# An opening in four quarters of the features instead of two halves, with fillers ahead of the norm's sum and a filter transform in two spectra instead of three

## The chip, the cores and the metric

The kernel runs on one core of a Trainium2 chip. Its time is the device time of one execution in microseconds; lower is better. One core has a TensorE for matrix products (the profile lists its matmuls as PE and its weight loads as PEld), a VectorE (DVE), a ScalarE (ACT), a GpSimd (POOL) and a SyncE (SP), which here only issues transfers. Matmuls add up in eight banks of PSUM; everything else lies in SBUF.

## The reference

The kernel computes two layers of a trunk for 128 context tokens and 128 latent tokens, with 1024 features, all in float32. What matters for the change is the start of a layer:

```python
mod = jax.nn.silu(cond) @ p['w_ada'] + p['b_ada']
sh1, sc1, g1, sh2, sc2, g2 = jnp.split(mod, 6, axis=-1)
h = rms_norm(x, p['norm1']) * (1 + sc1) + sh1
qa, ka, va, hy, qr, kr, vr, gr = jnp.split(h @ p['w_in'], split_points(), axis=-1)
...
def hyena_mixer(u, conv_w, conv_b, f_w1, f_b1, f_w2, f_b2, f_w3, skip):
    uc = short_conv(u, conv_w, conv_b)
    x0, x1, v = jnp.split(uc, 3, axis=-1)
    filt = hyena_filter(L, f_w1, f_b1, f_w2, f_b2, f_w3)
    return x0 * long_conv(v * x1, filt, skip)
```

`hyena_filter` is a small network with two sines that gives a filter of two taps' tables for 512 channels, scaled by a decay and divided by the sum of its magnitudes; `long_conv` multiplies the spectra of filter and signal (a real transform of length 256) and goes back. Attention, retention, the merge and a mixture of 16 experts follow; the change leaves them as they are.

## The kernel before

Tokens stand in columns: `h` holds 8 feature tiles of 128 partitions by 256 columns (128 context, 128 latent). The input projection is a row of units; a unit is 256 of its output features, with one weight piece of 1 MB and 16 matmuls of 128x256, two for each of the 8 feature tiles. Each engine has its own program in a fixed order, and the engines meet at semaphores. SP fetches the weights in the order of a plan (`weight_plan`), into slots that TensorE frees; POOL issues the transfers of parameters and constants.

A layer begins with the norm's sum (`norm_sum`: the squares of `x` times ones), from which VectorE and ScalarE make the reciprocal root, `rmsi`. VectorE scales the tiles (`norm_scale`), and both shift them, ScalarE the context columns and VectorE the latent ones (`norm_shift`). In layer 0 the scale and shift come from the conditioning product: `ada` multiplies the condition by a piece of `w_ada`, ScalarE copies the sums (`mod_rows`), TensorE turns them (`ada_turn`), VectorE adds the bias (`mod_add`). In layer 1 they are ready long before.

Layer 0 opens in two halves of the features: `ada(0, 0)` gives shift and scale of tiles 0 to 3, and `first_units_of_first` runs units 0 to 3 over these four tiles; within them stands `ada(0, 1)`, and then units 0 to 3 run over tiles 4 to 7. The transfers follow the same split: first the conditioning pieces of the first half and the first halves of the four units' weights, then the conditioning pieces of the second half, then the second halves of the weights. `spin` puts 16 fillers (ones times ones) between the norm's sum and the first conditioning product.

Between the units stand the steps of the filter (`filter_step`): 0 and 1 are the sines' products, 2 the taps, 3 the sum of their magnitudes, 4 the filter's spectra. The spectra are three pairs of matmuls, real part, imaginary part and a copy of the real part with another row 0. ScalarE copies them to SBUF once unit 3 has come out (`filt`), and starts the `decay_tables`, tables of retention's decay made by ScalarE and VectorE together, behind them.

For units 2 to 7 VectorE runs the short convolution on what the unit gives (lines 1819, into `uc_zt_dsum`), with one or more chunks of the next conditioning product between (`make_parts`, line 1903). At u equal to 3 it makes its part of the decay tables. After unit 7's convolution it multiplies two of the results to z (line 1811, 128x1024). TensorE transposes z (`z_transpose`, line 1009) right behind unit 7, goes on with unit 8, and transforms z later.

## Time and profile before

| what | value |
|---|---|
| time, median of 3 runs | 1124.31 us (1124.25 to 1126.82) |
| profiled execution: time, span | 1125.91 us, 1124.1 us |
| TensorE matmuls busy | 1084.1 us, 96% of the span |
| TensorE weight loads busy | 766.9 us, 68% |
| VectorE busy | 537.3 us, 48% |
| ScalarE busy | 210.3 us, 19% |
| GpSimd busy | 41.4 us, 4% |
| transfers | 351.38 MB, mean 313 GB/s |

The span runs from the first to the last instruction that the profiler saw; the execution's time is 1.8 us longer. Weight loads run beside matmuls, so their shares don't add. A float32 matmul of the program shows as two instructions in the trace.

### The profile page before, as it was taken

To read this page: it belongs to the slowest core of one execution; us is meant where nothing else is said; L and a number is where in the kernel's file an instruction comes from. 1 tells how busy PE (TensorE), PEld (TensorE's weight loads), DVE (VectorE), ACT (ScalarE), POOL (GpSimd) and SP (SyncE) were. 2 spreads that over 40 slices of the span, in tenths; PEclk is the share of its full clock that TensorE was granted. 3 is DMA by queue.
4 is the path that set the end of the run, shared out by engine and by line. 5 is a ranking of instruction groups with operands and counts; after the bars stand their busy time and mean duration, and the time that the engine had idled before them with its cause. 6 is when DMAs were issued, how large, how long until landed. Compare 5 with 4: busy or idle time off the path is not lost.

```text
span 1124.1 us, 15636 instructions
## 1 busy us (share of the span) xinstructions
PE 1084.1 (96%) x6000; PEld 766.9 (68%) x6000; DVE 537.3 (48%) x1175; ACT 210.3 (19%) x446; POOL 41.4 (4%) x84
## 2 busy tenths in 40 slices
PE   6999999999999999999899999999999999999995
PEld 5778888888887445454358888888888854454433
DVE  2378887677855411121063887656643461111103
ACT  3341012232012100111033311132310310000001
POOL 0001110000000000000000112000000000000000
PEclk9999999999999999999999999999999999999999
DMA  9757865675598899999985397466457889999993
GB/s 379 306 208 278 310 252 211 257 300 201 204 415 341 341 422 421 421 420 420 419 341 206 134 345 270 164 267 262 173 220 257 327 355 405 421 421 421 419 421 147
DMA packets 58383, 351.38 MB, mean 313 GB/s; under 512 B 7248, under 2 KB 7424, under 8 KB 23232
## 3 DMA queue, kind: packets, MB, share of 16 engines
q1 hardware_dynamic: 54144, 337.75, 75.5%
q0 software_dynamic: 4160, 12.58, 3.0%
q8 instruction: 50, 0.82, 0.3%
q14 instruction: 29, 0.24, 0.1%
HBM read 346.08 MB, written 2.65 MB: 310 GB/s over the span
## 4 chain that ended last, share of the span: by engine, by line
PE 87%; DMA 6%; DVE 3%; ACT 2%; issue 1%; SPq 0%; DVEq 0%; ACTq 0%
PE bank L947 27%; PE bank L1263 16%; PE bank L1133 7%; PE bank L1290 7%; PE bank L942 5%; PE bank L1154 5%; PE bank L1246 4%; DMA lent<-in_experts 4%; PE bank L1311 3%; PE bank L958 3%; DMA ring<-in_experts 2%; PE bank L931 1%; PE bank L871 1%; PE bank L1078 1%; PE bank L1016 1%
## 5 line engine op out<-in xcount | busy, mean ns | idle before, releaser
L947 PE MATMUL bank<-h,ring 128*128 128x256 f32 x1472 | 324.8, 380 | 0.0
L947 PEld LDWEIGHTS bank<-h,ring 128*128 128x128 f32 x1472 | 277.4, 190 | 40.5 <-issue 3.7
L1903 DVE SCALAR_TENSOR_TENSOR ring<-ring 128x1024 f32<-128x1024 f32 x160 | 189.6, 1223 | 16.8 <-DMA ring<-in_mod_weights 7.3
L1263 PE MATMUL bank<-ring,gates 128*32 128x512 f32 (+2 forms) x560 | 119.7, 593 | 2.4 <-ACTq L1767 2.0
L1263 PE MATMUL bank<-lent,gates 128*32 128x512 f32 (+2 forms) x456 | 115.7, 610 | 4.5 <-DMA lent<-in_experts 3.8
L1263 PEld LDWEIGHTS bank<-ring,gates 128*32 128x32 f32 (+2 forms) x560 | 35.4, 120 | 57.0 <-issue 54.5
L1263 PEld LDWEIGHTS bank<-lent,gates 128*32 128x32 f32 (+2 forms) x456 | 34.9, 127 | 54.6 <-issue 53.5
L2417 DVE COPY uc_zt_dsum<-bank 128x512 f32<-128x512 f32 x14 | 9.7, 692 | 107.4 <-PE bank L1290 107.4
L1133 PE MATMUL bank<-lent,ring 128*128 128x256 f32 x256 | 56.4, 380 | 0.0
L942 PE MATMUL bank<-ring,h 128*128 128x256 f32 x256 | 56.2, 379 | 0.0
L1311 PEld LDWEIGHTS bank<-gates,uc_zt_dsum 128*128 128x128 f32 x224 | 41.4, 190 | 21.1 <-issue 16.1
L1311 PE MATMUL bank<-gates,uc_zt_dsum 128*128 128x256 f32 x224 | 52.3, 385 | 3.4 <-DVE uc_zt_dsum L2417 1.8
L1154 PE MATMUL bank<-uc_zt_dsum,ring 128*128 128x256 f32 x256 | 55.6, 379 | 0.0
L1290 PE MATMUL bank<-ring,gates 128*32 128x512 f32 (+2 forms) x272 | 53.7, 594 | 1.5 <-issue 1.2
L1246 PE MATMUL bank<-uc_zt_dsum,gates 128*128 128x128 f32 x448 | 54.7, 281 | 0.4 <-DVE uc_zt_dsum L1811 0.4
L1246 PEld LDWEIGHTS bank<-uc_zt_dsum,gates 128*128 128x128 f32 x448 | 52.9, 197 | 2.4 <-issue 1.6
L1819 DVE SCALAR_TENSOR_TENSOR gates<-gates,bank 128x512 f32<-128x512 f32 x14 | 9.6, 687 | 92.9 <-issue 75.4
L1154 PEld LDWEIGHTS bank<-uc_zt_dsum,ring 128*128 128x128 f32 x256 | 48.6, 190 | 6.6
L1133 PEld LDWEIGHTS bank<-lent,ring 128*128 128x128 f32 x256 | 48.5, 190 | 6.5
L942 PEld LDWEIGHTS bank<-ring,h 128*128 128x128 f32 x256 | 48.2, 190 | 6.3
L1290 PE MATMUL bank<-lent,gates 128*32 128x512 f32 (+2 forms) x184 | 47.2, 594 | 0.0
L1811 DVE TENSOR_TENSOR gates<-gates,bank 128x512 f32<-128x512 f32 x14 | 9.6, 688 | 78.1 <-PE bank L1263 78.1
(287 smaller groups left out, 1207.0 us busy)
## 6 DMA issues: line engine op xcount, KB each, us to landing
ring<-in_weights SPq DMA_DIRECT2D x84, 1024.0 KB, 7.8
ring<-in_experts SPq DMA_DIRECT2D x84, 1024.0 KB, 15.4
lent<-in_experts SPq DMA_DIRECT2D x66, 1024.0 KB, 15.4
ring<-in_mod_weights SPq DMA_DIRECT2D x80, 512.0 KB, 4.8
h<-in_experts SPq DMA_DIRECT2D x10, 1024.0 KB, 18.7
uc_zt_dsum<-in_experts SPq DMA_DIRECT2D x9, 1024.0 KB, 18.4
par_rinv_condT<-in_experts SPq DMA_DIRECT2D x6, 1024.0 KB, 13.7
va_vr<-in_experts SPq DMA_DIRECT2D x6, 1024.0 KB, 10.6
```

The lines of the kernel that those rows point to most:

```text
L871: last = pe.matmul(bank[b][32 * j:32 * j + 32, 0:256], condT[:, k, :], w[:, 4 * (k % 2) + j, :], start=(k == 0), stop=(k == KT - 1), skip_ ...
L931: last = pe.matmul(bank[4][:, 0:TOK], ones[:, :], h[:, k, :], start=(k == 0), stop=(k == KT - 1))
L942: last = pe.matmul(bank[b][:, g * 256:(g + 1) * 256], h[:, k, g_cols(g)], w[:, k, :], start=(k == 0), stop=(k == KT - 1))
L947: last = pe.matmul(bank[b][:, c * TOK:(c + 1) * TOK], w[:, k, c * P:(c + 1) * P], h[:, k, :], start=(k == 0), stop=(k == KT - 1))
L958: last = pe.matmul(bank[u][:, c * TOK:(c + 1) * TOK], w[:, k, c * P:(c + 1) * P], h[:, k, :], start=(k == 0 and c == 0), stop=(k == KT - 1 ...
L1133: last = pe.matmul(bank[b][:, c * TOK:(c + 1) * TOK], w[:, k, d * P:(d + 1) * P], src[:, k, :], start=(k == 0), stop=(k == 3))
L1154: last = pe.matmul(out[c], w[:, k, c * P:(c + 1) * P], merged[:, k, :], start=(k == 0), stop=(k == KT - 1))
L1246: last = pe.matmul(bank[4 + half][:, c * P:(c + 1) * P], htok[:, g, k * P:(k + 1) * P], pick[p % 2][:, g, :], start=(g == 0), stop=(g == 1))
L1263: last = pe.matmul(bank[b][rows, :], hgat[:, 4 * half + f, rows], w[j][:, f, :], start=(half == 1 and f == 0), stop=(half == 0 and f == 3) ...
L1290: last = pe.matmul(bank[5 - half][rows, :], actT[p % 2][:, f, rows], w[j][:, f, :], start=(f == 0), stop=(f == 3), skip_group_check=True)
L1311: last = pe.matmul(bank[dt // 2][:, (dt % 2) * TOK:(dt % 2 + 1) * TOK], ysb[:, dt * P:(dt + 1) * P], matrix, start=(fresh and dt % 2 == 0) ...
L1903: last = dve.scalar_tensor_tensor(out, w, 0.5, cond_wide[:, c, :], ALU.mult, ALU.mult, accum_out=mod_all[:, of, row, c:c + 1])
```

## The change

The opening goes through four quarters of the features, two tiles each: `ada(0, q)` takes one quarter of the old width twice as often (two pieces of 1 MB for each quarter, where each half had four), and units 0 to 3 run over two tiles four times. The weights of these units come in four transfers each. VectorE scales tiles 0 and 1 alone before the first shift. The fillers, 14 instead of 16, stand ahead of the norm's sum. The filter's spectra are two pairs of matmuls: the copy of the real part with another row 0 is now put together by ScalarE's copies, four in place of three, one of them of a single row. In layer 0 the spectra stand behind unit 4, in layer 1 where they were, between the norm's sum and the first units. In both layers the copies and the decay tables now stand at u equal to 4, one unit later.

The first place is TensorE at its start. `h,ones` is the norm's sum, `ones` the fillers, `par_rinv_condT` the condition and `cst` the identity of a transpose; `h,ring` and `h,lent` are units over two weight buffers, 16 matmuls in a whole unit; `64x128` are steps of the filter. Before:

```order
L931 MATMUL bank<-h,ones 128x256 x8
L859 MATMUL bank<-ones 128x128 x16
L871 MATMUL bank<-ring,par_rinv_condT 32x256 x32
L883 MATMUL bank<-cst,par_rinv_condT 128x128 x2
L958 MATMUL bank<-h,ring 128x256 x8
L895 MATMUL bank<-cst,par_rinv_condT 64x128
L958 MATMUL bank<-h,lent 128x256 x8
L900 MATMUL bank<-sm,par_rinv_condT 64x128
L958 MATMUL bank<-h,lent 128x256 x8
L871 MATMUL bank<-ring,par_rinv_condT 32x256 x32
```

After:

```order
L852 MATMUL bank<-ones 128x128 x14
L921 MATMUL bank<-h,ones 128x256 x8
L864 MATMUL bank<-ring,par_rinv_condT 32x128 x32
L875 MATMUL bank<-cst,par_rinv_condT 128x128
L948 MATMUL bank<-h,ring 128x256 x8
L864 MATMUL bank<-lent,par_rinv_condT 32x128 x32
L948 MATMUL bank<-h,ring 128x256 x4
L875 MATMUL bank<-cst,par_rinv_condT 128x128
L948 MATMUL bank<-h,lent 128x256 x4
L948 MATMUL bank<-h,ring 128x256 x4
L885 MATMUL bank<-cst,par_rinv_condT 64x128
```

The fillers went ahead of the sum, a conditioning product has rows of 128 columns where it had 256, with one turn and not two, and units 0 to 3 stand in pieces of four matmuls with a conditioning product in each round.

The second place is TensorE from the taps to the first transposes of z (`cst,uc_zt_dsum`). `par_rinv_condT,sm` are the taps, `va_vr,ones` their sum, `va_vr,cst` the spectra. Before:

```order
L909 MATMUL bank<-par_rinv_condT,sm 128x512 x2
L958 MATMUL bank<-h,lent 128x256 x8
L915 MATMUL bank<-va_vr,ones 128x512 x2
L958 MATMUL bank<-h,lent 128x256 x16
L922 MATMUL bank<-va_vr,cst 128x512
L923 MATMUL bank<-va_vr,cst 128x512
L922 MATMUL bank<-va_vr,cst 128x512
L923 MATMUL bank<-va_vr,cst 128x512
L922 MATMUL bank<-va_vr,cst 128x512
L923 MATMUL bank<-va_vr,cst 128x512
L947 MATMUL bank<-h,ring 128x256 x64
L1009 MATMUL bank<-cst,uc_zt_dsum 128x128 x4
```

After:

```order
L899 MATMUL bank<-par_rinv_condT,sm 128x512 x2
L948 MATMUL bank<-h,ring 128x256 x8
L948 MATMUL bank<-h,lent 128x256 x4
L905 MATMUL bank<-va_vr,ones 128x512 x2
L937 MATMUL bank<-h,ring 128x256 x16
L912 MATMUL bank<-va_vr,cst 128x512
L913 MATMUL bank<-va_vr,cst 128x512
L912 MATMUL bank<-va_vr,cst 128x512
L913 MATMUL bank<-va_vr,cst 128x512
L937 MATMUL bank<-h,ring 128x256 x48
L992 MATMUL bank<-cst,uc_zt_dsum 128x128 x4
```

Unit 4 stands ahead of the spectra, which have one pair of matmuls less, and units 5 to 7 behind them, where units 4 to 7 stood. From the taps on, units 1 to 3 have 8 + 16 matmuls left before, and 8 + 4 after.

The third place is VectorE from the convolution of units 2 and 3 to z. `uc_zt_dsum<-bank,...` are convolutions, `ring,modT` chunks, `lent<-par_rinv_condT` and the rows after it the decay tables, `uc_zt_dsum<-uc_zt_dsum 128x1024` is z. Before, with 14 rows of the tables left out:

```order
L1819 SCALAR_TENSOR_TENSOR uc_zt_dsum<-bank,par_rinv_condT,uc_zt_dsum 128x2x127 x8
L1811 TENSOR_TENSOR lent<-par_rinv_condT 128x2x64
L1972 TENSOR_REDUCE sm<-lent 128x2
...
L1811 TENSOR_TENSOR uc_zt_dsum<-uc_zt_dsum,lent 128x512
L1903 SCALAR_TENSOR_TENSOR ring,modT<-ring 128x1024 x2
L1819 SCALAR_TENSOR_TENSOR uc_zt_dsum<-bank,par_rinv_condT,uc_zt_dsum 128x2x127 x4
L1903 SCALAR_TENSOR_TENSOR ring,modT<-ring 128x1024 x2
L1819 SCALAR_TENSOR_TENSOR uc_zt_dsum<-bank,par_rinv_condT,uc_zt_dsum 128x2x127 x4
L1903 SCALAR_TENSOR_TENSOR ring,modT<-ring 128x1024 x2
L1811 TENSOR_TENSOR uc_zt_dsum<-uc_zt_dsum 128x1024
```

After, with the same rows left out:

```order
L1807 SCALAR_TENSOR_TENSOR uc_zt_dsum<-bank,par_rinv_condT,uc_zt_dsum 128x2x127 x8
L1878 SCALAR_TENSOR_TENSOR ring,modT<-ring 128x1024 x2
L1807 SCALAR_TENSOR_TENSOR uc_zt_dsum<-bank,par_rinv_condT,uc_zt_dsum 128x2x127 x4
L1799 TENSOR_TENSOR lent<-par_rinv_condT 128x2x64
L1948 TENSOR_REDUCE sm<-lent 128x2
...
L1799 TENSOR_TENSOR uc_zt_dsum<-uc_zt_dsum,lent 128x512
L1878 SCALAR_TENSOR_TENSOR ring,modT<-ring 128x1024 x2
L1807 SCALAR_TENSOR_TENSOR uc_zt_dsum<-bank,par_rinv_condT,uc_zt_dsum 128x2x127 x4
L1878 SCALAR_TENSOR_TENSOR ring,modT<-ring 128x1024 x2
L1799 TENSOR_TENSOR uc_zt_dsum<-uc_zt_dsum 128x1024
```

The same rows stand in both; two chunk instructions and the convolution of unit 4 moved ahead of the tables.

The diff, cut to its core (left out: the constants' tables, the weights' layout on the host, and the counts of semaphores in the decay tables):

```diff
-ADA_PIECES = 4
+ADA_PIECES = 2
+ADA_QUARTERS = 4
...
-OPENING = [("ada", 0, 0)] + [("proj", 0, u) for u in range(FIRST_UNITS)] + [("ada", 0, 1)]
-OPENING_DONE = [("ada", 0, 0), ("ada", 0, 1)] + [("proj", 0, u) for u in range(FIRST_UNITS)]
+OPENING = ([("ada", 0, 0)] + [("proj", 0, u) for u in range(FIRST_UNITS)] +
+           [("ada", 0, q) for q in range(1, ADA_QUARTERS)])
+OPENING_DONE = [("ada", 0, q) for q in range(ADA_QUARTERS)] + [("proj", 0, u) for u in range(FIRST_UNITS)]
...
-                        if transfers((kind, layer, number)) == 2:
+                        if transfers((kind, layer, number)) > 1:
                             begun.append((n, weights[dense, :, :]))
-                            fetch(weights[dense, :, :], slice(0, PIECE // 2))
+                            fetch(weights[dense, :, :], slice(0, PIECE // ADA_QUARTERS))
                         else:
                             fetch(weights[dense, :, :])
                         dense += 1
-                    if (kind, layer, number) == OPENING[-1]:
+                    if kind == "ada" and number:
+                        cols = slice(PIECE // ADA_QUARTERS * number, PIECE // ADA_QUARTERS * (number + 1))
                         for at, source in begun:
 
-                            sp.wait_ge(s_weights_in[SLOT[at]], 16 * (FILL[at] - 1))
-                            sp.dma_start(slot_of(at)[:, PIECE // 2:], source[:, PIECE // 2:]).then_inc(
+                            sp.wait_ge(s_weights_in[SLOT[at]], 16 * (FILL[at] - ADA_QUARTERS + number))
+                            sp.dma_start(slot_of(at)[:, cols], source[:, cols]).then_inc(
                                 s_weights_in[SLOT[at]], 16)
...
-            last = [item for item in PLAN if item in OPENING].index(("ada", 0, 1))
-            first = sum(PLAN_PIECES[kind] for kind, _, _ in PLAN[:last])
+            first = sum(PLAN_PIECES[kind] for kind, _, _ in OPENING[:-1])
...
-                    w = piece(256)
-                    for k in (2 * i, 2 * i + 1):
+                    w = piece(P)
+                    for k in range(4 * i, 4 * i + 4):
                         for j in range(4):
-                            last = pe.matmul(bank[b][32 * j:32 * j + 32, 0:256], condT[:, k, :],
-                                             w[:, 4 * (k % 2) + j, :], start=(k == 0), stop=(k == KT - 1),
+                            last = pe.matmul(bank[b][32 * j:32 * j + 32, 0:P], condT[:, k, :],
+                                             w[:, 4 * (k % 4) + j, :], start=(k == 0), stop=(k == KT - 1),
                                              skip_group_check=True)
...
-                for t in range(2):
-                    last = pe.transpose(bank[b][:, t * P:(t + 1) * P],
-                                        mod_row[:, n % 2, t * P:(t + 1) * P], ident)
-                last.then_inc(s_mod_sum, 1)
+                pe.transpose(bank[b][:, 0:P], mod_row[:, n % 2, 0:P], ident).then_inc(s_mod_sum, 1)
...
-                    for b, a0, a1 in ((5, "cf", "cf1"), (6, "s0", "s1"), (7, "nq", "nq1")):
+                    for b, a0, a1 in ((5, "cf", "cf1"), (6, "s0", "s1")):
                         take(b)
...
             def first_units_of_first():
...
-                for u in range(3):
-                    begin(u)
-                    for k in range(4):
-                        proj_part(0, u, w[u], k)
-                    if u < 2:
-                        filter_step(0, u)
-                begin(3)
-                ada(0, 1, 6)
-                for k in range(2):
-                    proj_part(0, 3, w[3], k)
-                ada_turn(0, 1, 7)
-                for k in range(2, 4):
-                    proj_part(0, 3, w[3], k)
-                for u in range(FIRST_UNITS):
-                    landed(at[u])
-                    for k in range(4, KT):
-                        last = proj_part(0, u, w[u], k)
-                    last.then_inc(s_weights_used, 1)
-                    if u != 2:
-                        filter_step(0, 2 + (u + 1) // 2)
+                for q in range(ADA_QUARTERS):
+                    for u in range(FIRST_UNITS):
+                        landed(at[u], ADA_QUARTERS - 1 - q)
+                        for k in (2 * q, 2 * q + 1):
+                            last = proj_part(0, u, w[u], k)
+                        if q == ADA_QUARTERS - 1:
+                            last.then_inc(s_weights_used, 1)
+                            if u == 0:
+                                filter_step(0, 2)
+                            continue
+                        if u == 0 and q:
+                            filter_step(0, q - 1)
+                        if u == 1:
+                            ada(0, q + 1, 6)
+                        if u == 2:
+                            ada_turn(0, q + 1, 7)
+                filter_step(0, 3)
...
             pe.wait_ge(s_ones_set, 3)
+            spin(5, 14)
             norm_sum(0)
             for layer in range(DEPTH):
                 if layer == 0:
                     pe.wait_ge(s_cond_ready, 1)
-                    spin(6, 16)
-                    ada(0, 0, 4)
-                    ada_turn(0, 0, 5)
+                    ada(0, 0, 6)
+                    ada_turn(0, 0, 7)
                     first_units_of_first()
                 else:
                     first_units(layer)
                 for u in range(U_MERGE):
                     if u >= (2 if layer else 4):
                         proj(layer, u)
+                    if u == 4 and layer == 0:
+                        filter_step(0, 4)
...
-                sc_e.activation(mod_row[:, n % 2, :], bank[b][:, 0:256], ACT.Copy).then_inc(
+                sc_e.activation(mod_row[:, n % 2, 0:P], bank[b][:, 0:P], ACT.Copy).then_inc(
...
-                    mod_rows(0, 0, 4)
-                    norm_shift(0, range(4))
-                    hid_sine(0, 0)
-                    hid_sine(0, 1)
-                    mod_rows(0, 1, 6)
-                    norm_shift(0, range(4, KT))
+                    for q in range(ADA_QUARTERS):
+                        mod_rows(0, q, 6)
+                        norm_shift(0, (2 * q, 2 * q + 1))
+                        if 0 < q < 3:
+                            hid_sine(0, q - 1)
...
-                    if u == 3:
-                        for n in range(3):
-                            sc_e.wait_ge(s_spectrum_sum, 3 * layer + n + 1)
-                            sc_e.activation(filt[:, n, :], bank[5 + n][:, :], ACT.Copy).then_inc(
-                                s_bank_free[5 + n], 1)
+                    if u == 4:
+                        sc_e.wait_ge(s_spectrum_sum, 2 * layer + 1)
+                        sc_e.activation(filt[:, 2, :], bank[5][:, :], ACT.Copy).then_inc(s_decay_act, 1)
+                        sc_e.activation(filt[:, 0, :], bank[5][:, :], ACT.Copy).then_inc(s_bank_free[5], 1)
+                        sc_e.wait_ge(s_spectrum_sum, 2 * layer + 2)
+                        sc_e.activation(filt[:, 1, :], bank[6][:, :], ACT.Copy, scale=C("rest"))
+                        sc_e.wait_ge(s_decay_act, 5 * layer + 1)
+                        sc_e.activation(filt[0:1, 2, :], bank[6][0:1, :], ACT.Copy).then_inc(
+                            s_bank_free[6], 1)
                         decay_tables()
...
+            def mod_add(q, b):
+                at = slice(2 * q, 2 * q + 2)
...
+                dve.wait_ge(s_mod_sum, ada_at(0, q) + 1)
+                src = bank[b][:, 0:P].rearrange("p (a t c) -> p a t c", a=2, t=2)
+                link(tt(mod_all[:, 0, 0:16, :].rearrange("p (a t) c -> p a t c", a=2)[:, :, at, :], src[:, :, :, 0:2],
+                        M(0, "b_ada")[:, 0:16].rearrange("p (a t) -> p a t", a=2)[:, :, at].unsqueeze(3).broadcast_to(
+                            [P, 2, 2, 2]), ALU.add))
                 dve.sem_inc(s_bank_free[b], 1)
+                link(stt(amp_all[:, 0, 0, at, :], mod_all[:, 0, 8 + 2 * q:10 + 2 * q, :], 1.0,
+                         M(0, "norm1")[:, at].unsqueeze(2).broadcast_to([P, 2, 2]), ALU.add, ALU.mult))
                 dve.sem_inc(s_mod_ready, 1)
...
-                    norm_scale(0)
-                    mod_add(0, 0, 5)
-                    norm_shift(0, range(4))
-                    sine_arg(0, 0)
-                    sine_arg(0, 1)
-                    mod_add(0, 1, 7)
-                    norm_shift(0, range(4, KT))
+                    norm_scale(0, (0, 1))
+                    for q in range(ADA_QUARTERS):
+                        mod_add(q, 7)
+                        norm_shift(0, (2 * q, 2 * q + 1))
+                        if q == 0:
+                            norm_scale(0, range(2, KT))
+                        elif q < 3:
+                            sine_arg(0, q - 1)
                     dve.wait_ge(s_consts_in, 16)
                     dve.wait_ge(s_params_in, 16)
                     taps_decay(0)
...
-                    if u == 3:
+                    if u == 4:
                         decay_tables()
```

## Rows read from the trace of the kernel before

**Rows 1.** The profile's page, section 4: the chain that ended last, shares by engine.
```profile
PE 87%; DMA 6%; DVE 3%; ACT 2%; issue 1%; SPq 0%; DVEq 0%; ACTq 0%
```

**Rows 2.** Timeline, all engines, 0 to 72: start us, us, engine line op out<-in xcount [idle before <-releaser].
```profile
1.14 0.20 POOL L772 MEMSET ones_half<- 128x128 bf16 x1
...
6.94 6.56 PE L931 MATMUL bank<-h,ones 128*128 128x256 f32 x16 [6.94 <-ACT h L1461]
...
13.34 3.73 PE L859 MATMUL bank<-ones 128*128 128x128 f32 x32
...
16.39 2.77 DVE L1811 TENSOR_TENSOR h<-x,rmsi 128x256 f32<-128x256 f32 x8
...
17.00 3.66 PE L871 MATMUL bank<-ring,par_rinv_condT 128*32 128x256 f32 x64
...
21.79 0.75 DVE L1811 TENSOR_TENSOR modT<-bank,modp 128x4 f32<-128x4 f32 x4 [2.62 <-PE bank L883]
...
22.94 1.65 ACT L1475 ACTIVATE h<-h,modT,amp 128x128 f32<-128x128 f32 x4 [1.82 <-DVEq L1860]
...
23.58 5.09 PE L958 MATMUL bank<-h,ring 128*128 128x256 f32 x16 [1.91 <-ACT h L1475]
```

**Rows 3.** Timeline, TensorE alone, 0 to 75.
```profile
28.96 3.72 PE L958 MATMUL bank<-h,lent 128*128 128x256 f32 x16
...
47.95 1.99 PE L909 MATMUL bank<-par_rinv_condT,sm 64*128 64x512 f32 x4
...
53.43 1.88 PE L915 MATMUL bank<-va_vr,ones 128*128 128x512 f32 x4
...
55.14 7.07 PE L958 MATMUL bank<-h,lent 128*128 128x256 f32 x32
...
63.24 1.12 PE L922 MATMUL bank<-va_vr,cst 128*128 128x512 f32 x2 [1.03 <-DVEq L1924]
...
68.50 6.85 PE L947 MATMUL bank<-h,ring 128*128 128x256 f32 x31
```

**Rows 4.** Timeline, all engines, 64 to 100.
```profile
70.04 0.29 DVE L1811 TENSOR_TENSOR lent<-par_rinv_condT 128x128 f32<-128x128 f32 x1
...
80.51 1.22 DVE L1903 SCALAR_TENSOR_TENSOR ring<-ring 128x1024 f32<-128x1024 f32 x1
...
82.81 2.02 DVE L1819 SCALAR_TENSOR_TENSOR uc_zt_dsum<-bank,par_rinv_condT,uc_zt_dsum 128x254 f32<-128x254 f32 x4
...
91.90 1.22 DVE L1811 TENSOR_TENSOR uc_zt_dsum<-uc_zt_dsum 128x1024 f32<-128x1024 f32 x1
...
96.12 0.60 PE L1009 MATMUL bank<-cst,uc_zt_dsum 128*128 128x128 f32 x4
```

**Rows 5.** Timeline, all engines, layer 1, 550 to 625 and 625 to 645.
```profile
576.00 3.62 PE L931 MATMUL bank<-h,ones 128*128 128x256 f32 x16
...
583.02 0.49 ACT L1475 ACTIVATE h<-h,modT,amp 128x128 f32<-128x128 f32 x1 [2.35 <-DVE h L1811]
...
584.60 13.98 PE L958 MATMUL bank<-h,ring 128*128 128x256 f32 x64
...
613.34 1.57 ACT L1590 ACTIVATE lent<-bank 128x512 f32<-128x512 f32 x3
...
637.33 1.22 DVE L1811 TENSOR_TENSOR uc_zt_dsum<-uc_zt_dsum 128x1024 f32<-128x1024 f32 x1
...
639.85 0.60 PE L1009 MATMUL bank<-cst,uc_zt_dsum 128*128 128x128 f32 x4
```

**Rows 6.** Windows: PE, PEld, DVE, ACT, POOL busy us, PEclk, DMA share, GB/s.
```profile
23.00:26.40 3.40, 2.82 (x7) 2.31 (x8) 1.12 (x4) 2.87 (x5) 0.00 (x0) 0.50 1.02 429
24.00:44.00 20.00, 20.00 (x134) 14.91 (x133) 4.38 (x19) 3.18 (x7) 1.59 (x3) 0.94 1.02 420
```

**Rows 7.** DMA issues, 2.1 to 2.8 and 34.3 to 34.6: KB, us to landing.
```profile
ring<-in_weights SPq DMA_DIRECT2D x1, 1024.0 KB, 9.7
...
cst<-in_consts POOLq DMA_DIRECT2D x1, 1345.0 KB, 10.5
```

74 lines of the change are left out of this document (25 added, 49 removed), and 4 rows, old and new, of the table before.

## The prediction, on record before the changed kernel ran

> **What bounds the kernel now.** I read the chain that ended last first: 87% of the span goes through TensorE [rows 1]. A microsecond is won only where TensorE waits, runs slowly or has work taken away, and where nothing else takes its place. So I went on to the timelines of the two places that the change touches, engine by engine, then to the granted clock and the transfers.
>
> In the opening [rows 2] the norm's sum runs from 6.94 to 13.50. Sixteen matmuls take 6.56 us there; the same sum takes 3.62 us in layer 1 [rows 5]. At 0.41 us each, against 0.23, that is the 1.2 GHz level; TensorE had done nothing before it. The mean, root and reciprocal then lead to the first scaled tile at 16.39. The conditioning product waits behind fillers until 17.00, its sums come back turned at 21.79, the shift starts at 22.94, and the first unit of the projection at 23.58. From 20.7 to 23.58 TensorE has next to nothing to do (its last 1.91 us are idle), and the clock stands at 0.50 from 23.0 to 26.4 [rows 6]: sixteen matmuls take 5.09 us where the next sixteen take 3.72 [rows 2, 3], a loss of 1.4 us.
>
> From 23.58 on TensorE is busy but for 1.03 us at 63.24, ahead of the spectra [rows 3]. The important reading is who follows: VectorE's chain of the Hyena branch ends with the product z at 91.90 + 1.22 = 93.12, and TensorE transposes it at 96.12 [rows 4]. There are only 3.0 us between the two. In layer 1 z is ready at 638.55 and is transposed at 639.85 [rows 5], 1.3 us.
>
> **The change, part by part.** All sums are against the profiled execution, 1125.9 us (its span of 1124.1 and 1.8 around it); the median of the runs is 1.6 lower.
>
> *Norm's sum.* Fourteen fillers of 128 columns, 28 instructions in the trace, may start when the constant tiles are set, at 1.34 [rows 2]. At the slow level a half-width instruction takes half of 0.41, so they end at about 1.4 + 5.7 = 7.1. If the clock has risen by then, the sum takes 3.62 and ends at 10.7; I take 11.0. Bounds: 10.6 (6.94 + 3.62) and 13.7 (7.1 + 6.56, no rise). Before it was 13.50.
>
> *From the sum to the first unit.* Before, the first scaling started 2.89 us after the sum. Now two of the eight scalings (2.77/8 = 0.35 each) come first, then one add in place of four (0.75 for four). From the first of four adds to the shift it was 1.15; three adds of 0.2 less make 0.55, and the shift reaches TensorE 0.64 later. The first unit starts 2.9 + 0.7 + 0.55 + 0.64 = 4.8 us after the sum, at 15.8, against 23.58. The conditioning quarter is hidden under this: its second piece lands as the same transfer did before, at 2.1 + 9.7 = 11.8 [rows 7]; half a quarter of matmuls, the copy and one transpose are done before 14.6, when the two scalings end.
>
> *From the first unit to its last quarter.* Before, 23.58 to 47.95 is 24.4 us. In that stretch units 1 to 3 now do three quarters and not one half: three more quarters of 1.75 (7.07 for four [rows 3]), 5.2 us. Three conditioning quarters stand in place of one half: a half takes 3.66 [rows 2], sixty-four instructions in groups of four that run side by side. Half as many columns should take half, 1.8, so I add 3 x 1.9 - 3.7 = 2.0. A transpose and changes of form add 0.4. TensorE has the same pause of some 2.9 us before the first unit, so I keep the slow stretch of 1.4. The last quarter then begins at 15.8 + 24.4 + 7.6 = 47.8: **almost where it was (47.95)**. The 7.8 us that the start gains are work that was moved ahead, not saved.
>
> Bounds of the conditioning quarter: 1.8 to 3.6. The fillers of before bear on the low end: 32 instructions with 128 columns each side take 3.73 [rows 2], 0.12 each, and a group of four at that pace makes 1.9.
>
> *Ahead of z.* All of this sits between TensorE's last quarter and z. On TensorE there are now the taps (2.0), three quarters (5.2), the taps' sum (1.7), unit 4 (6.9), the spectra with four matmuls and not six (3.5 of 5.26), and units 5 to 7 (20.7): 40 us, against 48.2 before. Unit 4 covers the wait of 1.03. On VectorE nothing is removed. The orders in the section on the change show the same rows, with one chunk and unit 4's convolution ahead of the decay tables. From TensorE's last quarter to z it took 93.12 - 47.95 = 45.2 us, and it does so again: the tanh, the taps' scaling, four to six convolutions and the tables of 10.5 us (70.04 to 80.51 [rows 4]) are one chain in program order, and ScalarE serves it in the same steps. So z is ready at 47.8 + 45.2 = 93.0 and is transposed at 93.1: **3.0 us won of the 8 that TensorE alone would win**; TensorE now stands idle for some 5.3 us. Its clock will fall again there. Price: 1.4 (the slow stretch at 23.0) to 2.9 (the first sum, 6.56 - 3.62); I take 2.2. Layer 0 gives -0.8 us.
>
> *Layer 1.* The spectra stand between the norm's sum and the first unit, which starts at 584.60 though its tile is shifted by 583.02 + 0.49 [rows 5]. A third of the spectra less lets it start at 583.65: -0.95. But the tables wait for unit 4 here too. ScalarE starts one unit later (6.9), VectorE has one chunk and one convolution already done (2 x 1.22 + 2.02 = 4.5 [rows 4]), and there is a fourth copy (1.57/3 [rows 5]): z comes 6.9 - 4.5 + 0.5 = 2.9 us later, with 1.3 to spare: +1.6. A pause of 1.6 us may cost some clock as well, 0 to 1.4; I take 0. Layer 1 gives +0.65.
>
> *Transfers.* The projection's halves (0.52 MB) become quarters. From 24 to 44, when halves are under way, the queues carry 420 GB/s [rows 6]; a queue that is never empty hides what one transfer costs, and each quarter is asked for while a conditioning piece is under way. The rest of the parameters and constants still starts behind the last conditioning piece, and lands at about 45 as before (34.4 + 10.5 [rows 7]), ahead of 47.8. The Trainium skill (DMA: Bandwidth & Descriptors, section Measured) says to batch transfers to 1 MiB or more, which speaks against 256 KB quarters. By that rule the opening's transfers would be the bound, a rival below; this trace disagrees for halves, at 420 GB/s.
>
> *What passes on.* Later stages, with their waits for the experts' transfers, only move: those transfers follow slots that TensorE frees.
>
> **Sum:** -0.8 + 0.65 = -0.15 us, 1125.75 as a profiled execution, 1124.2 against the median. A measurement of this kernel tells 0.3%, 3.4 us, from no change.
>
> **Rivals.**
> - *The advance passes whole* (6%): z is not late, because VectorE's chain closes up by 5 us. TensorE's own work ends at 47.8 + 40 = 87.8: -8.3, and -0.95 in layer 1, 1115. For it: the tables hold VectorE idle for some microseconds. Against: those waits are on ScalarE's own exponentials, which stay.
> - *No slow stretches* (10%): the clock stays up at both pauses. The last quarter starts at 46.4, z is transposed at 91.7: -4.4 + 0.65, 1120.5. Against: it fell at 23.0 after a pause like the first.
> - *Slower: the conditioning quarters cost what halves did* (8%), because loading the stationary columns sets the pace and the 128 moving columns do not. Three times 1.75 and 0.9 ahead of the first unit make 6.2 us: +3.2 + 2.2 + 0.65, 1130.3. It decides against the change once a quarter takes over 2.8. The Trainium skill (TensorE: Matmul & The Clock Gate, Back-to-back issue gap) says that load and matmul together set the spacing, about 81 ns at 128 columns; sixty-four such would be an estimated 5.2 us. This trace disagrees for this form: 57 ns at 256 columns.
> - *Slower: small transfers* (5%). If a quarter takes as long as a half, sixteen against eight of 1.25 us (0.52 MB at 420 GB/s) add 10 us; the constants land at 54.8, the last quarter starts 7.0 late: +4.0 + 2.2 + 0.65, 1131.
> - *The fillers do not lift the clock* (9%): the sum ends at 13.7, z is transposed at 95.8: -0.3 + 2.2 + 0.65, 1126.8.
>
> **Chances.** My forecast has 62%, with a range of its own from 1121.5 to 1127.0. Faster by over 0.3% are the first rival, half of the second and a little of the forecast's edge: 13%. Slower by over 0.3% are the third and fourth, a quarter of the fifth, and some 5% for a wait that I have not seen: 20%. The rest, 67%, is within 0.3%. The range from 1120.6 to 1128.6 leaves out the first, third and fourth rivals.
>
> **What would show it.** Right: the norm's sum at about 0.22 us per instruction, ending near 11; the first unit near 16; the last quarter of unit 0 near 48; an idle time of about 5 us ahead of the first z transpose, put down to VectorE, and the clock at 0.50 behind it; 1 to 2 us idle ahead of layer 1's. Wrong: a last quarter that starts before 46 or after 50, conditioning quarters over 2.5 us, no idle time at z, or a wait for a transfer in the opening.

## The result

The changed kernel takes 1126.49 us (median of 20 runs, 1123.44 to 1128.06), the kernel before 1123.13 us (20 runs, 1121.43 to 1126.82). The ratio is 1.0022, with a 95% interval from 1.0014 to 1.0031: **some 2.5 us slower**, where I had forecast no change, 0.15 us faster. A second measurement of both gave 1.0019 (1.0008 to 1.0030).

Nearly every step of the opening came as forecast, and the layer lost all the same at a place where I had put nothing. TensorE alone, in the profile after (start us, us, engine line op, out<-in, xcount, idle before and its releaser):

```profile
1.40 5.48 PE L852 MATMUL bank<-ones 128*128 128x128 f32 x28 [1.40 <-POOL ones_half L766]
6.97 3.72 PE L921 MATMUL bank<-h,ones 128*128 128x256 f32 x16
...
15.46 5.38 PE L948 MATMUL bank<-h,ring 128*128 128x256 f32 x16 [1.61 <-ACT h L1460]
20.77 1.96 PE L864 MATMUL bank<-lent,par_rinv_condT 128*32 128x128 f32 x64
...
45.64 1.89 PE L948 MATMUL bank<-h,ring 128*128 128x256 f32 x8
49.23 2.86 PE L899 MATMUL bank<-par_rinv_condT,sm 64*128 64x512 f32 x4 [1.70 <-DMA cst<-in_consts]
52.02 6.17 PE L948 MATMUL bank<-h,ring 128*128 128x256 f32 x16
...
61.47 7.07 PE L937 MATMUL bank<-h,ring 128*128 128x256 f32 x32
...
96.46 0.66 PE L992 MATMUL bank<-cst,uc_zt_dsum 128*128 128x128 f32 x4 [3.77 <-DVEq L2008]
```

These answer to [rows 2 to 4]. Behind the fillers the norm's sum takes 3.72 us instead of 6.56. That it ran at the lower level before is read from this duration alone: the profile's granted clock stands at 1.00 in both stretches (6.9 to 13.5 before, 6.9 to 10.7 after). The first unit starts at 15.46 instead of 23.58. A conditioning quarter, half as wide as one of the old halves, takes 1.96 us instead of 3.66. TensorE is done with the last quarter of unit 0 at 45.64 + 1.89 = 47.53. Then it stands still for 1.70 us until the constants have landed, and the taps start at 49.23, later than the 47.95 of before. What follows runs slowly: the taps take 2.86 and the next sixteen matmuls 6.17, where the rows of before have 1.99 and 3.72. The granted clock there (PE, PEld, DVE, ACT, POOL busy, PEclk, DMA share, GB/s):

```profile
44.00:49.20 5.20, 3.53 (x17) 2.76 (x15) 0.93 (x4) 1.91 (x4) 0.00 (x0) 1.00 1.02 428
49.20:58.00 8.80, 8.77 (x20) 5.69 (x21) 3.31 (x6) 4.95 (x5) 0.00 (x0) 0.61 0.07 27
```

In the second line the clock stands at a mean of 0.61, so most of these 8.8 us ran at the lower of the two levels, 1.2 and 2.4 GHz. The transfers are full up to 49.2 and nearly empty behind it: the wait ends when the queues do. Who used them is in the transfers from 37.4 to 49.3 of the same profile (queue: packets, MB, share; and the issue of the constants with its us to landing):

```profile
q0 software_dynamic: 393, 2.81, 56.7%
q1 hardware_dynamic: 360, 2.19, 44.8%
...
cst<-in_consts POOLq DMA_DIRECT2D x1, 1217.5 KB, 11.2
```

and in the timelines of the two queues that issue them:

```profile
32.22 0.91 SPq L686 DMA_DIRECT2D ring<-in_weights  x2
```

```profile
37.44 0.54 POOL L779 DMA_DIRECT2D par_rinv_condT<-in_params  x1 [34.35 <-DMA lent<-in_weights]
37.97 0.54 POOL L781 DMA_DIRECT2D cst<-in_consts  x1
```

POOL waits for the last conditioning piece and asks for the constants at 37.97; before it was 34.4. By then SyncE has asked for the weights of units 4 and 5, 2 MB of which nothing is needed before 61.47. SyncE's queue (q1) moves 2.19 MB while POOL's (q0) moves 2.81 (parameters, constants and most of the condition's rows). In the kernel before, the last conditioning piece lands 3.6 us earlier, and SyncE asked for these weights 3.3 us behind the constants (the timelines of POOL and SyncE):

```profile
33.88 0.54 POOL L786 DMA_DIRECT2D par_rinv_condT<-in_params  x1 [30.80 <-DMA ring<-in_weights]
34.41 0.54 POOL L788 DMA_DIRECT2D cst<-in_consts  x1
```

```profile
37.75 1.19 SPq L693 DMA_DIRECT2D ring<-in_weights  x2
```

Layer 1 went by the sum. VectorE's z and TensorE's first unit and transposes there, to set beside [rows 5]:

```profile
583.41 14.05 PE L948 MATMUL bank<-h,ring 128*128 128x256 f32 x64 [0.62 <-ACT h L1460]
...
639.09 1.22 DVE L1799 TENSOR_TENSOR uc_zt_dsum<-uc_zt_dsum 128x1024 f32<-128x1024 f32 x1
...
640.42 0.66 PE L992 MATMUL bank<-cst,uc_zt_dsum 128*128 128x128 f32 x4 [1.52 <-DVEq L2008]
```

From the norm's sum of layer 1 (575.74) to the transposes it takes 64.68 us; before it took 639.85 - 576.00 = 63.85.

Last, the waits of TensorE, summed over the span (waited for: us in total, times, longest):

```profile
PE bank L1246 <- DMA lent<-in_experts: 3.6, 1, 3.6
...
PE bank L1246 <- DMA ring<-in_experts: 2.5, 1, 2.5
```

The first stands in layer 0 and was 3.8 before. The second is near the end of layer 1; before, it was 0.4. In the chain that ended last, DMA and VectorE have grown at TensorE's expense, against 87%, 6% and 3% in [rows 1]:

```profile
PE 80%; DMA 8%; DVE 6%; ACT 3%; issue 1%; SPq 1%; DVEq 0%; POOL 0%; ACTq 0%; POOLq 0%
```

### The profile page after: what moved, and what is told of

Its sections match the earlier page's. It is cut to its first block, busy times and chain, and to the rows that moved or that the text cites. A ratio compares the mean times of both kernels' runs of the same rounds, so it can differ in the third digit from the quotient of the medians.

```text
span 1126.3 us, 15891 instructions
## 1 busy us (share of the span) xinstructions
PE 1083.9 (96%) x6116; PEld 767.8 (68%) x6116; DVE 537.0 (48%) x1173; ACT 212.2 (19%) x450; POOL 41.4 (4%) x84
## 4 chain that ended last, share of the span: by engine, by line
PE 80%; DMA 8%; DVE 6%; ACT 3%; issue 1%; SPq 1%; DVEq 0%; POOL 0%; ACTq 0%; POOLq 0%
PE bank L937 23%; PE bank L1246 15%; PE bank L1273 8%; PE bank L1116 7%; PE bank L932 5%; PE bank L1137 5%; PE bank L1229 5%; PE bank L1294 4%; DMA lent<-in_weights 3%; DMA h<-in_experts 3%; DMA lent<-in_experts 2%; PE bank L948 2%; SPq L686 1%; DMA cst<-in_consts 1%; DVE uc_zt_dsum L1807 1%
```

## The experiments

Three theories: **A**, the constants come late, and with them the clock falls; **B**, VectorE's chain to z sets the layer, and the later tables lengthen it; **C**, the stream of experts sets the end, and what is won ahead of it is given back there. The table has each run's ratio to the kernel before (95% interval) and, from its profile, the start of the taps and of z's transposes in layer 0, the start of z's transform, and the time from the norm's sum to z's transposes in layer 1.

| kernel | ratio | taps | z turned | transform | layer 1 |
|---|---|---|---|---|---|
| before | 1 | 47.95 | 96.12 | 110.37 | 63.9 |
| before_again | 0.9994 (0.9979 to 1.0010) | 46.87 | 95.03 | 109.28 | 63.9 |
| after | 1.0022 (1.0014 to 1.0031) | 49.23 | 96.46 | 110.84 | 64.7 |
| after_again | 1.0019 (1.0008 to 1.0030) | 49.38 | 94.60 | 111.75 | 64.6 |
| constants_first | 1.0006 (0.9993 to 1.0018) | 47.29 | 92.68 | 109.23 | 64.6 |
| tables_u3_layer1 | 1.0000 (0.9987 to 1.0013) | 48.82 | 94.38 | 110.38 | 63.0 |
| sums_after_z | 0.9963 (0.9948 to 0.9977) | 49.02 | 90.91 | 105.22 | 63.0 |
| both | 0.9929 (0.9913 to 0.9944) | 47.30 | 88.77 | 103.08 | 63.0 |
| both_no_fillers | 0.9963 (0.9948 to 0.9977) | 49.18 | 90.68 | 104.98 | 63.0 |
| z_sooner | 0.9949 (0.9929 to 0.9969) | 47.01 | 86.98 | 101.23 | 63.0 |
| opening_alone | 1.0032 (1.0020 to 1.0045) | 49.79 | 96.99 | 112.98 | 65.0 |
| spectra_only | 0.9953 (0.9935 to 0.9970) | 46.20 | 92.66 | 106.91 | 63.0 |
| spectra_sums | 0.9974 (0.9963 to 0.9986) | 46.33 | 92.78 | 107.04 | 63.0 |
| before_sums_after_z | 0.9998 (0.9983 to 1.0014) | 46.41 | 94.57 | 108.82 | 63.9 |
| before_four_transfers | 1.0015 (1.0001 to 1.0030) | 48.78 | 100.12 | 114.38 | 63.9 |
| spectra_sums_four | 0.9988 (0.9971 to 1.0005) | 47.60 | 96.09 | 110.34 | 63.0 |

Profiles of the same opening differ, too. With the old one the first unit starts between 22.20 and 23.58, and its sixteen matmuls take 5.09 and 5.38 us in before and before_again but 3.69 in the five others. In the new opening they take 5.25 or 5.38, and 3.69 in tables_u3_layer1 and z_sooner. So a difference of up to 1.7 us between two kernels in the columns from the taps to the transform can come from the first unit and not from the edit.

**The two kernels again.**

> The changed kernel once more, for what repeats. Theory A (late constants): TensorE waits 1.7 us for the constants ahead of the taps again, the four matmuls of the taps and the sixteen behind them run at the lower clock (about 2.9 and 6.2 us), and z of layer 0 is transposed near 96.5. Theory B (late tables): 1.5 us of waiting ahead of z in layer 1 again. Theory C (the experts' stream): the wait for experts at the end of layer 1, 0.4 us before and 2.5 after, is chance and comes out anywhere from 0.3 to 3 us here. Ratio to before 1.002.

> The kernel before once more, for what repeats. Theory C (the experts' stream is chance): its wait for experts at the end of layer 1, 0.4 us in the first profile, comes out between 1 and 2.5 us, as in the four profiles of changed kernels. Theory A and B: z of layer 0 is transposed at 96.1 without a wait, z of layer 1 without one, and nothing waits for the constants. Ratio 1.000.

The wait for the constants is there again, 1.88 us. The slow stretch is not: the taps take 1.99 us. It comes behind z instead, after a wait of 5.09 us. The profile of after_again, TensorE and then the windows:

```profile
49.38 1.99 PE L899 MATMUL bank<-par_rinv_condT,sm 64*128 64x512 f32 x4 [1.88 <-DMA cst<-in_consts]
...
94.60 1.12 PE L992 MATMUL bank<-cst,uc_zt_dsum 128*128 128x128 f32 x4 [5.09 <-DVEq L2008]
```

```profile
49.30:58.00 8.70, 8.62 (x32) 6.04 (x33) 3.65 (x7) 5.60 (x7) 0.96 (x2) 1.00 0.05 22
95.00:105.00 10.00, 10.00 (x37) 8.47 (x36) 9.22 (x16) 0.60 (x1) 0.00 (x0) 0.73 0.91 325
```

From z's transposes to its transform it takes 17.15 us here, against 14.25 before: 2.9 us. So in each of the two profiles one of the two pauses costs some 3 us of clock, and not the same one: here the expectation missed. It missed in before_again too, where the last experts are waited for 0.2 us and not 1 to 2.5; in after_again it is 1.7, within what was expected. More on that below.

**Constants ahead of unit 4's weights.**

```diff
+                if (kind, layer, number) == ("proj", 0, FIRST_UNITS):
+                    sp.wait_ge(s_consts_in, 16)
                 if kind != "moe":
```

> SyncE waits for the constants before it asks for unit 4's weights, so that the constants don't share the queues with them. Theory A: the constants land near 44.5 instead of 49.2, TensorE doesn't wait ahead of the taps, the taps start near 47.5 and the matmuls behind them run at the full clock (2.0 and 3.7 us), z of layer 0 is transposed near 93 instead of 96.5, and the time falls by 3 to 4 us against the changed kernel, to a ratio near 0.999 of before. Theory B: the wait ahead of z in layer 0 stays about as long (4 to 5 us), because VectorE's chain only starts earlier; layer 1 keeps its 1.5 us. Theory C: the 3 us are given back in the wait for experts, and the time stays at 1.002.

The constants land 7.8 us after they are asked for, the taps start at 47.29 at the full clock, and z's transposes 3.8 and 1.9 us earlier than in the two profiles of the changed kernel:

```profile
47.29 1.99 PE L901 MATMUL bank<-par_rinv_condT,sm 64*128 64x512 f32 x4
...
92.68 1.12 PE L994 MATMUL bank<-cst,uc_zt_dsum 128*128 128x128 f32 x4 [5.25 <-DVEq L2010]
```

```profile
cst<-in_consts POOLq DMA_DIRECT2D x1, 1217.5 KB, 7.8
```

This is the prediction's layer 0, nearly to the number: z turned at 92.68 (93.1 forecast), 5.25 us idle ahead of it (5.3), and slow behind it (16.55 us to the transform, 2.3 more than before; 2.2 forecast). Theory A holds for layer 0 in the profiles, and so does theory B's part, that the wait ahead of z stays. The fall of 3 to 4 us that was expected did not come: the ratio fell from 1.0019 to 1.0006, 1.5 us, and the intervals overlap, so by the times alone it is not settled.

**Layer 1's tables, one unit earlier again.**

```diff
-                    if u == 4:
+                    if u == (3 if layer else 4):
```

> In layer 1 alone the copies of the spectra and the decay tables stand at u equal to 3 again. Theory B: z of layer 1 is ready 2.9 us earlier, the wait of 1.5 us ahead of its transposes is gone, and the time falls by 1.5 to 2 us against the changed kernel, to 1.0005 of before. Theory A: layer 0 keeps its wait for constants and its slow stretch. Theory C: the first experts in layer 1 arrive as late as before, and the time stays within 0.5 us of the changed kernel.

The wait of 1.5 us ahead of z in layer 1 is gone (63.0 us, not 64.7), and the ratio is 1.0000, 2.1 us below 1.0019, with intervals that overlap. Theory B holds for layer 1.

**VectorE's last rows of the tables behind z.**

```diff
                     dve.sem_inc(s_decay_vector, 1)
+
+                def decay_sums():
+
                     dve.wait_ge(s_decay_act, 5 * layer + 5)
...
                 dve.sem_inc(s_z_ready, 1)
+                decay_sums()
```

> VectorE's last rows of the decay tables, which wait 3.9 us for ScalarE's exponentials, stand behind z in both layers. Theory B: z of layer 0 is ready about 4 us earlier (near 92.5), so TensorE's wait of 3.8 us ahead of it is gone or under 0.5 us, and so is the 1.5 us in layer 1; with the clock kept up the time falls by 5 us against the changed kernel, to 0.998 of before. Theory A: the wait for constants stays at 1.7 us, with the slow stretch behind it. Theory C: the 5 us come back as waits for experts and the time falls by less than 2 us.

> The kernel before with VectorE's last rows of the decay tables behind z, as in sums_after_z, where it won 6 us. Theory B: in the kernel before z is ready 3.0 and 1.3 us ahead of its transposes, so nothing waits for it; z is ready 4 us earlier and the time doesn't move, ratio 1.000 (0.999 to 1.001). Rival: the rows behind z, or ScalarE, cost or win by themselves, and the time falls by 4 us or more here too, ratio 0.996.

The rows that the edit moves begin with VectorE's longest wait on its road to z. This is the wait in the profile after, and TensorE in the profile of sums_after_z:

```profile
85.84 0.23 DVE L1970 CAST upto_now<-cst 128x128 bf16<-128x128 f32 x1 [3.85 <-ACT sm L1555]
```

```profile
49.02 2.49 PE L899 MATMUL bank<-par_rinv_condT,sm 64*128 64x512 f32 x4 [1.58 <-DMA cst<-in_consts]
...
90.91 0.66 PE L992 MATMUL bank<-cst,uc_zt_dsum 128*128 128x128 f32 x4
```

On the changed kernel z is turned at 90.91 without a wait, though the taps are as late as they were. The time falls by 0.0056 of 1124 us, 6 us. On the kernel before the same edit gives 0.9998. That is theory B at its clearest: VectorE's chain bounds the new opening and not the old one. And theory C falls: the 6 us come through to the end; the waits for experts are 3.4 and 1.7 us, against 3.0 and 1.7 in after_again.

**Both edits.**

> The changed kernel with both edits: SyncE waits for the constants ahead of unit 4's weights, and VectorE's last rows of the tables stand behind z. Theories A and B together: the taps start at 47.4 at the full clock, TensorE is done with unit 7 near 87.6, z is ready near 88.7, and its transposes start near 89 after a wait of about 1 us, 2 us earlier than in sums_after_z; ratio 0.9945 of before. If the constants' wait cost nothing once z is early, the ratio stays at 0.9963.

In layer 0 the two add up. TensorE waits 1.34 us for z, and the transform follows as soon behind it as in the kernel before (14.31 us, 14.25 before):

```profile
47.30 1.99 PE L901 MATMUL bank<-par_rinv_condT,sm 64*128 64x512 f32 x4
...
88.77 0.66 PE L994 MATMUL bank<-cst,uc_zt_dsum 128*128 128x128 f32 x4 [1.34 <-DVEq L2013]
```

At 0.9929 (1116.33 us against 1123.85) this is the best kernel of the study. In layer 0 it is 2.1 us ahead of sums_after_z, which has the constants late; between constants_first and the mean of the two profiles of the changed kernel it is 2.1 us too. The times say more, 0.0034 or 3.8 us: 1.2 us of it is the wait for the last experts, 0.5 us here and 1.7 in sums_after_z, whose cause is open (see below).

**Without the fillers, and z sooner still.** The first takes out the fillers, the second moves a chunk of conditioning from ahead of z to behind it.

```diff
-            spin(5, 14)
...
-AT_HOOK = [[1, 1, 1, 6,
+AT_HOOK = [[1, 1, 0, 7,
```

> The kernel with both edits, without the fillers ahead of the norm's sum. Prediction's step: the sum then runs at the lower clock, 5.1 to 6.6 us instead of 3.7, and everything in layer 0 follows 1.5 to 2.8 us later: the first unit near 17.5, the taps near 49.5, z near 91, ratio 0.9929 + 0.002 = 0.995. Rival: the fillers only move the lower clock to another place (the pause ahead of the first unit), and the ratio stays at 0.993.

> The kernel with both edits, with the chunk behind unit 5's convolution in layer 0 made behind z instead (six chunks there become seven). Theory B: z is ready 2.4 us earlier, the 1.3 us that TensorE still waits ahead of it are gone, z is transposed near 87.5 and the ratio falls by 0.001 to 0.992. Rival: what is made later delays the rotations behind it and the ratio stays or rises.

Without fillers the sum takes 5.34 us and all of layer 0 follows 1.9 us later (taps at 49.18, transform at 104.98); the times say 3.8 us, and in the profile 1.5 us of waiting for experts' weights at line 1275 and 0.5 us more at the last experts make up most of the rest. The fillers are worth their place. In z_sooner z is turned 1.8 us earlier, without a wait, as expected, and nothing is won all the same: TensorE then waits 1.57 us for weights (0.34 with the two edits alone) and 2.0 us for VectorE. The ratio is 0.9949, not the 0.992 of theory B; its interval overlaps that of the kernel with both edits, so the rival is right that nothing falls, and a rise is not shown. The profiled run, 1121.59 us, is among the two slowest of six (median 1118.33):

```profile
104.68 7.17 PE L939 MATMUL bank<-h,ring 128*128 128x256 f32 x32 [1.57 <-DMA ring<-in_weights]
...
146.27 1.13 PE L1034 MATMUL bank<-lent,va_vr 128*128 128x128 f32 x8 [2.00 <-DVEq L2035]
```

**One part alone.** spectra_only is the kernel before with the two spectra and ScalarE's copies, the tables left at u equal to 3; opening_alone is the changed kernel with three spectra.

> The kernel before with the two spectra alone: no quarters, no fillers moved, the tables at u equal to 3 and the spectra where they were. If my terms for the spectra are right, TensorE has 1.7 us less to do in layer 0 and starts the units of layer 1 0.95 us earlier, z stays ahead of its transposes in both layers (2.5 and 0.8 us), and the time falls by 2.7 us, ratio 0.9976. Rival: the fourth copy on ScalarE delays the tables, z comes late and nothing is won, ratio 1.000.

> The changed kernel with three spectra again: the quarters, the fillers and the later tables alone. Theory B (z binds): the third pair of matmuls lies in TensorE's waits ahead of z in layer 0, so nothing is lost there (z transposed at 94 to 96.5 as in the changed kernel); in layer 1 the units start 0.9 us later and the wait ahead of z falls from 1.5 to about 1.1 us. The time is within 1 us of the changed kernel, ratio 1.002, although the two spectra alone gave 0.9953 on the kernel before. Rival: the parts add up, and the ratio is 1.002 + 0.0047, near 1.007.

> The kernel before with two spectra and with VectorE's last rows of the tables behind z, the opening in halves kept. Theory B: z is no bound in the old opening, so the ratio is that of the two spectra alone, 0.995; the difference to the kernel with both edits (0.9929) is what the opening in quarters is worth when z doesn't hold it back: z transposed at 88.8 against 92.7, some 3 us. Rival: the rows behind z win by themselves with two spectra, and the ratio is 0.993 or below, so that the quarters are worth nothing.

The two spectra alone win: 0.9953, and with the moved rows 0.9974; z bounds neither (turned at 92.66 and 92.78, without a wait), so the two should be alike. From the taps to the transform of z it takes 60.7 us instead of 62.4, in layer 1 63.0 instead of 63.9: 2.6 us, as expected, which fits 0.9974 (2.9 us) and is less than 0.9953 says. The opening alone costs: 1.0032. If the parts added up, the spectra would bring it to 1.0006 or less, and the rival had 1.007 for this kernel; the changed kernel has 1.0022. The intervals leave the sum open, but the profiles show where the spectra's part goes in layer 0. Behind the taps opening_alone and the first profile of the changed kernel are equally slow (9.03 us for the taps and the next sixteen matmuls), and in both z is turned 47.2 us behind the start of the taps. The wait ahead of it is 2.02 us with three spectra and was 3.77 with two, 1.75 us more, as much as the third pair takes (1.7):

```profile
96.99 0.66 PE L994 MATMUL bank<-cst,uc_zt_dsum 128*128 128x128 f32 x4 [2.02 <-DVEq L2006]
```

What the spectra save in layer 0 of the changed kernel is lost in TensorE's wait for z.

Against spectra_sums, both shows what the rest of the change is worth once the constants are early and z costs 1.34 us: z's transform at 103.08 instead of 107.04, 4 us, and 0.0045 in the ratios. That is not the quarters alone. Without the fillers (both_no_fillers) the transform is at 104.98, 2.1 us ahead of spectra_sums, in a profile whose first unit ran 1.7 us slower, and the ratios, 0.9963 and 0.9974, don't tell the two apart.

**Four transfers for each opening unit, in the old opening.** Only SyncE's transfers change; what is computed and when it may start stays.

```diff
-    return 2 if item in OPENING and item[0] == "proj" else 1
+    return 4 if item in OPENING and item[0] == "proj" else 1
...
+                            for c in (2, 3):
+                                cols = slice(PIECE // 4 * c, PIECE // 4 * (c + 1))
+                                sp.dma_start(slot_of(at)[:, cols], source[:, cols]).then_inc(
+                                    s_weights_in[SLOT[at]], 16)
```

> The kernel before, its work unchanged, with the weights of units 0 to 3 in four transfers each instead of two. Prediction's step (small transfers cost nothing where the queues are never empty): ratio 1.000, the taps near 47 as before. Theory D (the number of transfers shifts how the last experts' pieces arrive): the wait for experts at the end of layer 1 is 1.2 to 2.5 us and the stretch from z in layer 1 to the final norm 471.5 to 472.8 us. Theory C (chance, or the later start of the stream): 0 to 0.9 us and 470.4 to 471.1 us.

> The same four transfers in the kernel with the old opening, two spectra and VectorE's last rows of the tables behind z. Prediction's step: ratio as without them, 0.997. Theory D: the wait for experts rises from under 0.5 to 1.2 us or more, and the stretch from z in layer 1 to the final norm from 470.4 to 471.5 us or more. Theory C: both stay.

These two were meant for the experts, and tell more of the constants. In before_four_transfers the wait for the last experts is 0, and from z in layer 1 to the final norm it takes 470.9 us, so theory D fails there. In spectra_sums_four the wait is 1.0 us and the stretch 471.3, against 0 and 470.4 without the four transfers: short of what theory D asked for, a little over what theory C allowed. But TensorE now waits for the constants in the old opening too, 3.42 and 2.33 us, with the slow clock behind it:

```profile
48.78 3.78 PE L914 MATMUL bank<-par_rinv_condT,sm 64*128 64x512 f32 x4 [3.42 <-DMA cst<-in_consts]
52.49 6.40 PE L963 MATMUL bank<-h,lent 128*128 128x256 f32 x16
```

```profile
cst<-in_consts POOLq DMA_DIRECT2D x1, 1345.0 KB, 13.6
ring<-in_weights SPq DMA_DIRECT2D x1, 1024.0 KB, 10.1
```

Both are from the issues between 35.0 and 35.3: SyncE asks for unit 4's weights together with the constants, not 3.3 us behind them, and the constants take 13.6 us instead of 10.5 [rows 7]. SyncE asks 2.7 us earlier because TensorE, which frees the slots, is that much earlier: the first unit starts at 22.32 instead of 23.58 and takes 3.69 us instead of 5.09. The same is seen with two transfers, in before_sums_after_z, where SyncE asks 1.4 us behind the constants:

```profile
46.41 1.98 PE L909 MATMUL bank<-par_rinv_condT,sm 64*128 64x512 f32 x4 [0.36 <-DMA cst<-in_consts]
```

```profile
cst<-in_consts POOLq DMA_DIRECT2D x1, 1345.0 KB, 12.0
```

So the same 1345 KB take 10.5, 11.1 and 12.0 us where SyncE's request comes 3.3, 2.2 and 1.4 us behind them (before, before_again, before_sums_after_z), and 13.6 us where both come together (before_four_transfers). The order of the requests is enough to explain the late landing. That the number of transfers has no part in it is not shown.

## Why the prediction was wrong, step by step

**The step that failed** is the one on transfers: "The rest of the parameters and constants still starts behind the last conditioning piece, and lands at about 45 as before (34.4 + 10.5), ahead of 47.8." It starts behind the last conditioning piece, but at 37.97, and it lands at 49.2, 4.3 us later than before. The start is 3.6 us of that: SyncE now asks for three quarters of the four units' weights ahead of the last conditioning piece, where it asked for one half, 1 MB more, and 1 MB at 412 GB/s is an estimated 2.5 us. The late start alone would have done no harm: in constants_first the constants are asked for at 37.52, take 7.8 us and land at 45.3, ahead of TensorE. Beside SyncE's 2 MB they take 11.2 us. I carried over a landing time without asking what the queues hold ahead of and beside the transfer. The prediction had named "a wait for a transfer in the opening" as a sign of being wrong, and kept some 5% for a wait that it had not seen; this was that wait. The Trainium skill (DMA: Bandwidth & Descriptors, section Queues, rings and completion order) says that each DMA engine takes turns between the queues that have work for it. The rows agree: the two queues moved 2.81 and 2.19 MB side by side. A full queue hides what a transfer costs, as I wrote, but not its place: what is asked for early takes its share, needed or not.

What it cost: the taps 1.7 and 1.9 us later than TensorE was ready, 1.4 and 1.6 us later than forecast, and a second pause that can bring the clock down. z was ready at 94.49 in after_again (93.27 + 1.22; 93.0 forecast), and at 96.35 in the first profile (95.13 + 1.22), whose clock fell behind the taps. Against the forecast of 109.6 for z's transform (110.37 - 0.8) the two profiles of the changed kernel have 110.84 and 111.75, 1.3 and 2.2 us late; constants_first, which mends just this, has 109.23. These differences are rough, for profiles of the old opening with two transfers and three spectra differ by 1.6 us there (108.82 to 110.37). So by the profiles the step is worth 1.3 to 2.2 of the 2.6 us between forecast and result; by the times constants_first gives back 1.5 us, with overlapping intervals. The other term that the prediction put at nothing is under *What passes on*: the wait for the last experts, some 1.2 us (below).

**Right, by their numbers:** z as what holds TensorE back, and, by their times in the profile after, the fillers' end (6.88; 7.1 forecast), the sum's (10.69; 11.0), the first unit (15.46; 15.8), the conditioning quarter (1.96; 1.9), TensorE ready for the taps (47.53; 47.8). From the taps to z I forecast 45.2 us; after_again has 94.49 - 49.38 = 45.1 and the first profile, on the slow clock, 47.1. That TensorE's advance is lost at z is what sums_after_z showed. In layer 1 I forecast 0.65 and measured 0.8; the first unit came 0.9 us earlier relative to the norm's sum, as forecast, and z cost 1.8 (1.6 forecast). One slip has no part in the result: the prediction says that all sums stand against the profiled 1125.9 us, but the rivals' times are counted from the median, 1124.3.

**The clock** was put at 2.2 us, behind z alone. Where nothing waits at the taps (constants_first) it cost 2.3 us behind z, so that size was right. With the wait at the taps it came there in the first profile (1.99 to 2.86 and 3.72 to 6.17, 3.3 us, and 0.1 behind z) and behind z in the second (2.9).

**Not foreseen: the last experts.** In the old opening TensorE waits 0 to 0.9 us for them (5 profiles without four transfers), in the new 0.5 to 2.5 (9 profiles), some 1.2 us more. The two kernels with four transfers in the old opening wait 0 and 1.0, so the number of transfers is not seen to explain it, and both, with the new opening, waits 0.5. Its cause stays open.

**The rival that I priced for transfers** (quarters that take as long as halves) is out: between 13 and 40, when 256 KB quarters are under way among conditioning pieces of 1 MB, the queues carry 412 GB/s in the profile after, and 416 in the profile before.

```profile
13.00:40.00 27.00, 24.90 (x219) 19.99 (x215) 9.03 (x33) 5.08 (x11) 1.06 (x2) 0.94 1.03 412
```

It was the right place, the constants, with the wrong mechanism. By the batching rule of the Trainium skill (DMA: Bandwidth & Descriptors, section Measured) quarters of 256 KB would be slow transfers. This trace disagrees, at 412 GB/s.

## What to carry to other kernels

An advance on one engine is worth what the next chain lets through: find the chain (here VectorE's road to z) and shorten it in the same change, or it is lost. When transfers are cut or moved, list what each queue holds when the most urgent transfer is asked for, and hold back what is needed late; one wait on SyncE was worth 2 us of layer 0 here. A landing time read from the old trace is not a constant of the transfer.

## What the runs showed of the hardware

The lower clock behind a pause of TensorE came at different places in executions of the same work. Behind pauses of 1.6 to 2.0 us ahead of the taps, the taps and the sixteen matmuls behind them took 3.3, 0, 1.7, 1.6 and 3.3 us more than the 5.7 us at the full clock (after, after_again, tables_u3_layer1, sums_after_z, opening_alone). Behind z, pauses of 1.34, 2.02, 3.74, 3.77, 5.09 and 5.25 us cost 0.1, 1.7, 1.8, 0.1, 2.9 and 2.3 us up to the transform (both, opening_alone, tables_u3_layer1, after, after_again, constants_first). A single profile can't price a pause; several give a range.

How long a load takes from request to landing depended on what another queue had been asked for: the same 1217.5 KB took 7.8 us where SyncE waited for them and 11.2 us where it had asked for 2 MB of weights 5.8 us before.
